# Gate products, q and k transposes, pooled products and output rows of an attention layer put in another order

## What was changed

The 24 gate products are issued on VectorE after the norm of q and k and no longer before it. The 16 transposes of q and k are issued after the fourth of the five units of the projection, and ScalarE's copies of them follow that unit's. The pooled products come after the seventh head's product with v; three of the four mixing products come before the eighth head's, and the last after it. In the concatenated rows the pool half now stands first: the output weight's rows are rolled on the host to match, and the output projection waits for each half apart.

```diff
--- before.py
+++ after.py
@@ -1278,11 +1278,12 @@
                 product_tok("hy_in", (hT_hi, hT_lo), 2 * u, 2 * u)
                 if u == 0:
                     stack_sums("f", const("sum4", HEADS), HEADS)
-            pe.wait_ge(sem("qk_ready"), 1)
-            for i in range(4):
-                src = (q_tok, k_tok)[i // 2]
-                turn("qkT", i, [src[:, t, (2 * (i % 2) + c) * P:(2 * (i % 2) + c + 1) * P]
-                                for c in range(2) for t in range(NT)])
+                if u == 3:
+                    pe.wait_ge(sem("qk_ready"), 1)
+                    for i in range(4):
+                        src = (q_tok, k_tok)[i // 2]
+                        turn("qkT", i, [src[:, t, (2 * (i % 2) + c) * P:(2 * (i % 2) + c + 1) * P]
+                                        for c in range(2) for t in range(NT)])
 
             def logits(h):
 
@@ -1309,6 +1310,9 @@
                                    v_tok[:, k, cols], start=(k == 0), stop=(k == t), skip_group_check=True)
                 filled(mm, "att", 3 * h + 2)
 
+            def mixed_pool(g):
+                small_product("mix", g, pb("mix", g)[:, 0:T], [(pool_w[:, g, :], pooledT[:, g, :])])
+
             pe.wait_ge(sem("fgate"), 24)
             all_read(pe, "qkT", 4)
             logits(0)
@@ -1317,22 +1321,30 @@
             for h in range(FOX_H):
                 if h + 2 < FOX_H:
                     logits(h + 2)
+                if h == FOX_H - 1:
+                    all_read(pe, "pool", 4)
+                    for g in range(3):
+                        mixed_pool(g)
                 attended(h)
+                if h == FOX_H - 2:
+                    pe.wait_ge(sem("hy_params_in"), 64)
+                    for g in range(4):
+                        small_product("pool", g, pb("pool", g)[:, 0:T],
+                                      [(u_tok[:, j, g * P:(g + 1) * P], bands[:, j, g, :]) for j in range(NT)])
                 if h + 1 < FOX_H:
                     turn_weights(h + 1)
-            pe.wait_ge(sem("hy_params_in"), 64)
-            for g in range(4):
-                small_product("pool", g, pb("pool", g)[:, 0:T],
-                              [(u_tok[:, j, g * P:(g + 1) * P], bands[:, j, g, :]) for j in range(NT)])
-            all_read(pe, "pool", 4)
-            for g in range(4):
-                small_product("mix", g, pb("mix", g)[:, 0:T], [(pool_w[:, g, :], pooledT[:, g, :])])
+            mixed_pool(3)
             was_read(pe, "att", 3 * FOX_H - 1)
             turn_all("attT", att_tok, 4)
-            pe.wait_ge(sem("lo_catT"), 1)
-            all_read(pe, "attT", 2)
+
+            def half_of_catT(half):
+                if half:
+                    all_read(pe, "attT", 2)
+                else:
+                    pe.wait_ge(sem("lo_catT"), 1)
+
             for u in range(2):
-                product_tok("hy_out", (hT_hi, hT_lo), 2 * u, 2 * u)
+                product_tok("hy_out", (hT_hi, hT_lo), 2 * u, 2 * u, ready=half_of_catT)
             pe.wait_ge(sem("scaled"), 7)
             turn_tile("f0T", 0)
             pe.wait_ge(sem("f0_ready"), 1)
@@ -1933,8 +1945,9 @@
                 full(act, "hy_in", i)
                 step.read(fn(hy[i // 2][:, i % 2, :], pb("hy_in", i), ACT.Sigmoid if i // 2 == 3 else ACT.Copy),
                           "hy_in", i)
-            warm(ACT.Exp)
-            copy_units("qkT", 4, lambda i: buf(10)[:, i * 512:(i + 1) * 512])
+                if i == 7:
+                    warm(ACT.Exp)
+                    copy_units("qkT", 4, lambda i: buf(10)[:, i * 512:(i + 1) * 512])
             def turned_weights(h):
                 full(act, "att", 3 * h + 1)
                 if h >= 2:
@@ -1951,18 +1964,18 @@
                         accum_out=sml("sq", 1, 2 * h + 1)), "att_p")
                 if h:
                     turned_weights(h - 1)
-            turned_weights(FOX_H - 1)
             for g in range(4):
                 full(act, "pool", g)
                 step.read(fn(pooledT[:, g, :], pb("pool", g)[:, 0:T], ACT.Copy), "pool", g)
+            turned_weights(FOX_H - 1)
             for g in range(4):
                 full(act, "mix", g)
-                step.read(fn(catT[:, 4 + g, :], pb("mix", g)[:, 0:T], ACT.Copy, scale=p2("pool_scale", 4)[:, g:g + 1]),
+                step.read(fn(catT[:, g, :], pb("mix", g)[:, 0:T], ACT.Copy, scale=p2("pool_scale", 4)[:, g:g + 1]),
                           "mix", g)
-            fn(rbuf(4)[:, D:2 * D], buf(13)[:, D:2 * D], ACT.Copy).then_inc(sem("hi_catT"), 1)
+            fn(rbuf(4)[:, 0:D], buf(13)[:, 0:D], ACT.Copy).then_inc(sem("hi_catT"), 1)
             for i in range(2):
                 full(act, "attT", i)
-                fn(rbuf(4)[:, i * 512:(i + 1) * 512], pb("attT", i), ACT.Copy).then_inc(sem("hi_catT"), 1)
+                fn(rbuf(4)[:, D + i * 512:D + (i + 1) * 512], pb("attT", i), ACT.Copy).then_inc(sem("hi_catT"), 1)
             round_tiles("hy_out", 2, 3)
             round_tiles("ffn0", 0, 1)
             root(1, 0)
@@ -2612,11 +2625,6 @@
             dve.wait_ge(sem("f_ln"), 1)
             log1p_exp(sml("dA", 16), sml("dec", 16), sml("dec", 16, 16), sml("dec", 16, 32))
             step(stt(out=lf, in0=lf, scalar=0.0, in1=sml("dec", 16, 32), op0=ALU.min, op1=S))
-            for h in range(FOX_H):
-                lf0, lf1 = lf[:, h:h + 1], lf[:, FOX_H + h:FOX_H + h + 1]
-                step(ts(fgate[:, h, 0:P], gt, lf0, None, M), "fgate")
-                step(ts(fgate[:, h, P:2 * P], ones, lf1, None, M), "fgate")
-                step(ts(fgate[:, h, 2 * P:3 * P], gt, lf1, None, M), "fgate")
             rest_ahead("hy_in", 1, 10)
 
             qk = heads(buf(5))
@@ -2630,6 +2638,11 @@
             step(tt(qk, qk, spread(sml("rs", 32), HD), M))
             step(tt(qk[:, 0:16, :], qk[:, 0:16, :], rows(rows2[:, FOX_H:FOX_H + HD], 16), M))
             step(tt(qk[:, 16:32, :], qk[:, 16:32, :], rows(rows2[:, FOX_H + HD:FOX_H + 2 * HD], 16), M), "qk_ready")
+            for h in range(FOX_H):
+                lf0, lf1 = lf[:, h:h + 1], lf[:, FOX_H + h:FOX_H + h + 1]
+                step(ts(fgate[:, h, 0:P], gt, lf0, None, M), "fgate")
+                step(ts(fgate[:, h, P:2 * P], ones, lf1, None, M), "fgate")
+                step(ts(fgate[:, h, 2 * P:3 * P], gt, lf1, None, M), "fgate")
             rest_of_tiles("hy_in", 8, 9)
             rest_of_tiles("hy_out", 0, 1)
 
@@ -2664,9 +2677,9 @@
                 attend(h)
 
             dve.wait_ge(sem("hi_catT"), 1)
-            step(tt(rbuf(13)[:, D:2 * D], buf(13)[:, D:2 * D], rbuf(4)[:, D:2 * D].bitcast(F32), S), "lo_catT")
+            step(tt(rbuf(13)[:, 0:D], buf(13)[:, 0:D], rbuf(4)[:, 0:D].bitcast(F32), S), "lo_catT")
             for i in range(2):
-                at = slice(i * 512, (i + 1) * 512)
+                at = slice(D + i * 512, D + (i + 1) * 512)
                 dve.wait_ge(sem("hi_catT"), i + 2)
                 step.read(tt(rbuf(13)[:, at], pb("attT", i), rbuf(4)[:, at].bitcast(F32), S), "attT", i)
             rest_of_tiles("hy_out", 2, 3)
@@ -3003,7 +3016,7 @@
     hy = v["hy_w_in_2"][0]
     tok_tiles(hy[:, 0:4 * FOX_W])
     tok_tiles(hy[:, 4 * FOX_W + FOX_H:])
-    tok_tiles(v["hy_w_out_2"][0])
+    tok_tiles(np.roll(v["hy_w_out_2"][0], -FOX_W, axis=0))
 
     def ffn(i):
         cuts = [slice(b * F_E, (b + 1) * F_E) for b in range(D_FF // F_E)]
```

## The program it belongs to

```python
def _fox_pool_mixer(h, w_in, f_bias, q_gain, k_gain, pool_w, pool_scale, w_out):
    proj = h @ w_in
    q, k, v, og, f_logit, u = jnp.split(proj, SPLITS, axis=-1)
    q = _rmsnorm(heads(q), q_gain).transpose(0, 2, 1, 3)
    k = _rmsnorm(heads(k), k_gain).transpose(0, 2, 1, 3)
    v = heads(v).transpose(0, 2, 1, 3)
    log_f = jax.nn.log_sigmoid(f_logit + f_bias)
    cum = jnp.cumsum(log_f, axis=1).transpose(0, 2, 1)
    attn = _forgetting_attention(q, k, v, cum)      # softmax(q k / 8 + cum_q - cum_k, causal) v
    attn = attn * jax.nn.sigmoid(og)
    pool = _multiscale_causal_pool(u, pool_w, pool_scale)   # (band @ u) per group, @ pool_w, * scale
    return jnp.concatenate([attn, pool], axis=-1) @ w_out
```

## The kernel as it stood

| | |
|---|---|
| median of 3 runs | 1948.68 us (1945.17 to 1950.43) |
| the profiled execution | 1943.3 us, span 1941.5 us |
| mean granted TensorE clock | 0.957 |
| TensorE busy | 1770.4 us, 91% |
| VectorE busy | 917.8 us, 47% |
| ScalarE busy | 672.9 us, 35% |
| chain that ended last | PE 78%, DVE 9%, DMA 6%, ACT 3% |
| granted clock, 1170 to 1185 us | 1.00 |
| granted clock, 1191 to 1220 us | 0.73 |
| granted clock, 1220 to 1238 us | 0.81 |

### One profiled run, no edit

One profiled execution on the slowest core, in us unless ns is written; L12 is line 12 of the kernel. 1 busy time (PEld: TensorE's weight loads), 2 busy tenths in 40 slices (PEclk: granted clock), 3 DMA queues, 4 the chain that ended last, 5 costly groups with the idle time before them and its releaser, 6 DMA issues.

```text
span 1941.5 us, 29831 instructions
## 1 busy us (share of the span) xinstructions
PE 1770.4 (91%) x12438; PEld 1271.5 (65%) x12438; DVE 917.8 (47%) x1344; ACT 672.9 (35%) x950; POOL 499.5 (26%) x362
## 2 busy tenths in 40 slices
PE   5989999999769999999999589889997979969998
PEld 2889997795534444444444366668885749958887
DVE  4286623677712112121222665464456775765553
ACT  3454347442301112111111344444334443334342
POOL 1268887100133445454453100000000001400000
PEclk9999999999879999999999788889998989999999
DMA  8545551166599998979888532155444500023442
GB/s 357 183 151 181 195 178 63 66 239 255 237 426 423 419 381 326 393 297 421 354 333 350 205 110 107 55 200 189 180 181 144 194 22 25 4 87 147 180 178 102
DMA packets 64970, 414.41 MB, mean 213 GB/s; under 512 B 20612, under 2 KB 20628, under 8 KB 24528
## 3 DMA queue, kind: packets, MB, share of 16 engines
q0 software_dynamic: 37808, 218.05, 27.9%
q1 hardware_dynamic: 26624, 192.95, 26.6%
q10 hardware_dynamic: 416, 1.66, 0.2%
HBM read 550.99 MB, written 2.10 MB: 285 GB/s over the span
## 4 chain that ended last, share of the span: by engine, by line
PE 78%; DVE 9%; DMA 6%; ACT 3%; issue 3%; POOL 1%; DVEq 0%; POOLq 0%; ACTq 0%
PE ps L1063 12%; PE ps L804 10%; PE ps L805 10%; PE ps L806 10%; PE ps L1082 6%; PE ps L842 4%; PE ps L840 4%; PE ps L841 4%; PE ps L1096 3%; PE ps L858 2%; PE ps L1429 2%; PE ps L1049 1%; DMA ring<-in_moe_dn,arena 1%; DMA spare<-in_moe_gu,arena 1%; DMA arena<-in_moe_dn,arena 1%
## 5 line engine op out<-in xcount | busy, mean ns | idle before, releaser
L805 PE MATMUL ps<-ring_lo,arena_r 128*128 128x512 f32 x888 | 355.0, 400 | 0.0
L1063 PE MATMUL ps<-arena 128*32 128x512 f32 (+2 forms) x832 | 244.3, 601 | 6.9 <-DMA spare<-in_moe_gu,arena 4.2
L804 PE MATMUL ps<-arena_r 128*128 128x512 f32 x528 | 211.3, 400 | 9.7 <-DVE arena_r L2227 9.7
L842 PE MATMUL ps<-arena_r,ring_lo 128*128 128x256 f32 x768 | 217.5, 283 | 0.0
L806 PE MATMUL ps<-arena_r 128*128 128x512 f32 x528 | 207.4, 393 | 0.0
L1063 PE MATMUL ps<-ring,arena 128*32 128x512 f32 (+2 forms) x560 | 201.7, 601 | 3.0 <-DMA ring<-in_moe_gu,arena 1.0
L805 PEld LDWEIGHTS ps<-ring_lo,arena_r 128*128 128x128 f32 x888 | 171.0, 193 | 35.6
L2201 DVE TENSOR_TENSOR ring_lo<-ring,arena_r 128x2048 fp32r<-128x2048 f32 x66 | 150.7, 2291 | 77.5 <-ACT arena_r L1617 77.3
L1617 ACT ACTIVATE high<-ring 128x2048 fp32r<-128x2048 f32 x62 | 118.6, 1917 | 125.7 <-PE ps L840 64.8
L840 PE MATMUL ps<-arena_r,high 128*128 128x256 f32 x528 | 148.9, 282 | 3.0 <-DVE ring_lo L2201 1.3
L2573 DVE SCALAR_TENSOR_TENSOR arena<-ps,arena 128x256 f32<-128x256 f32 x38 | 18.4, 484 | 280.7 <-ACT arena L1741 280.7
(11 more groups left out here) (457 smaller groups left out, 3627.1 us busy)
## 6 DMA issues: line engine op xcount, KB each, us to landing
ring<-in_weights SPq DMA_DIRECT2D x183, 1024.0 KB, 4.8
arena<-in_ln POOLq DMA_DIRECT2D x2, 1024.0 KB, 7.4
arena<-in_lora POOLq DMA_DIRECT2D x1, 1152.0 KB, 5.4
arena<-in_x POOLq DMA_DIRECT2D x1, 1024.0 KB, 12.3
h_rows<-arena ACTq DMA_DIRECT2D x1, 1024.0 KB, 12.7
arena<-in_bands POOLq DMA_DIRECT2D x1, 1024.0 KB, 11.7
arena<-in_rw_kk_ka POOLq DMA_DIRECT2D x2, 512.0 KB, 7.4
arena<-in_rw_w0a POOLq DMA_DIRECT2D x1, 1024.0 KB, 4.8
```

What stands on the lines that cost most here:

```text
L804: head = pe.matmul(dst, hi, w, start=start, stop=False, skip_group_check=True)
L805: pe.matmul(dst, hi, rest, start=False, stop=False, skip_group_check=True)
L842: mm = pe.matmul(dst, rest, hi[:, k, :], start=False, stop=(k == count - 1))
L1063: mm = pe.matmul(pb("moe", mu("gu", i))[at, :], x_cols[:, k, at], gu_w[s % SETS][:, k * 512:(k + 1) * 512], start=(k == 0), stop=(k == KC ...
```

## Timing with the edit

The kernel now needs 0.7% less time.

The changed kernel took 1933.46 us (median of 9 runs, 1929.60 to 1941.72) against 1947.85 us for the kernel before beside it. The ratio is 0.993, 95% interval 0.9912 to 0.9949: about 13.6 us faster (0.007 x 1947.85).

What follows compares the result with a forecast made beforehand. TensorE bounds the stretch while weight-tile splits arrive in time, small attention steps in between. Gains 4.2 + 2.9 = 7.1, plus half of 5, less a little: about 8.5 us, giving 1940.2 us, 8 in 10 between 1933 and 1946.

Steps and rivals of the forecast that it cites:

- The gates moved off the third projection's split, and a new wait of 2.8 us ahead of the last projection: Projections: 7.7 us of gates go behind the q, k norm; 3.5 us wait goes, about 2.8 us wait comes.
- First logits 4.2 us earlier: Start of attention: first logits follow the last projection at once, near 1186.6 in place of 1190.81; gain 4.2 us.
- One chance in two that the first heads keep the full clock, worth 5 us: First 15 us of attention, before at half clock: dense projection ahead may keep clock up, some 5 us, half counted.
- the wait for the first softmax: First head of attention: a wait of over a microsecond remains, so the clock gain gets one chance in two.
- Output projection 2.9 us earlier by the pooled products among the heads: End of attention: 5.05 us of pooled products fill the last head's wait; output projection near 1237.6, not 1240.44; gain 2.9 us.
- "A little" off for what the clock may do later: Sum of the gains: a little less for later clock behaviour, leaving about 8.5 us.

## Afterwards

### Why the prediction was right, and what it sized wrong

The main cause of the gain, about 13.6 us of 1948 (ratio 0.993, 0.9912 to 0.9949), is that q and k are turned ahead of the last projection. The first logits then follow dense matmuls without the wait of 3.4 us for ScalarE's copies of the turned q and k, and TensorE keeps its full clock through the heads. That move alone made the kernel 7.8 us faster (ratio 0.9960, 0.9942 to 0.9978), and the heads, from the first logits to the seventh head's product with v, took 26.83 us at a granted clock of 1.00, where they took 32.89 us at 0.76. That it is the clock was shown by filling the wait with useless matmuls in the old order: the heads took 26.84 us. How much it is worth differs from trace to trace: in two other kernels that still waited, 3.23 us each, the half clock lasted about 14 and 10 us in place of 16, and the heads took 31.85 and 30.25 us. So the clock's share is between 3.4 and 6.0 us. The rest of the 13.6 us lies in the moved gates and pooled products once q and k are turned early; only traces show it, and 1.7 us of it stay open (below).

The forecast was 1940.2 us with a range of 1933 to 1946 and most of the chance on faster; measured were 1933.46 us, 0.46 us inside the edge, so that the range held it was close to luck. The direction and the mechanisms held, but the gain was 13.6 us (9.9 to 17.1) and not 8.5. Times from the anchor count from the add of the forget bias on VectorE, ahead of all that was moved. Point by point:

- **The gates moved off the third projection's split, and a new wait of 2.8 us ahead of the last projection.** Right: the wait of 3.5 us is gone, and one of 2.91 us stands ahead of the last projection, whose split starts 31.5 us after the add of the forget bias (30.4 before). With the gates moved alone, the kernel gained nothing (1.0011, 0.9997 to 1.0024), since the wait was 4.67 us there. In the full change the transposes of q and k fill part of it.
- **First logits 4.2 us earlier.** Right: 4.0 us, against the trace that it was worked out from. That trace was a good one for the kernel before: the half clock behind the third projection's wait of 3.5 us lasted 3.0 us in it, and about 6 us in four other kernels with the same wait, which costs some 1.4 us more.
- **One chance in two that the first heads keep the full clock, worth 5 us.** The chance was too low. They kept it, and in all five kernels without a wait ahead of the logits (the full change, three more with the transposes early, and the one with useless matmuls in the wait) the clock stayed at 0.98 to 1.00 through the heads. The 5 us were about right: 6.0 us in this pair of traces, 5.0 and 3.4 us against the two other kernels that waited. The doubt came from the wait for the first softmax. That wait was there, 1.15 us, and did not lower the clock. Entering only 2.5 us for it is about half of the 5.1 us by which the forecast fell short; with the whole 5 us it would have been 11.0 us, inside the measured interval.
- **Output projection 2.9 us earlier by the pooled products among the heads.** Mis-sized in this trace: from the seventh head's product to the output projection the full change is 4.6 us shorter. Moved alone, the pooled products brought 1.3 us there; with q and k turned early and the gates in their old place, and also with the gates behind the last projection's splits, they brought 2.9 us, the size forecast. In the full change they ran at full clock, 3.67 us instead of 5.05, and the granted clock was 1.00 over the whole stretch (0.80 before); in the other two it was 0.88, though their heads ran at full clock as well. The remaining wait of the output projection is for the split of the pool half, 2.37 us, in place of 4.00 us.
- **"A little" off for what the clock may do later.** The sum took off 1.1 us. There was nothing to take off: the stage behind the output projection's start was as long as before, 34.56 against 34.53 us.

Whether the parts add up is not settled. By the traces they shorten the stretch up to the feed-forward stage by 0.8 us (gates), 7.6 us (q, k) and 1.5 us (pool), 9.9 us in all, and together by 14.6 us. But all four are counted from the one good trace of the kernel before: were it 1.4 us longer, the gap of 4.7 us would be 1.9 us, about the 1.7 us by which the pooled products differ. The times do not decide either (8.4 us summed over the three parts against 13.6, where each figure has an interval of 2.6 to 4.2 us to either side). What the traces show is an effect behind the heads: 1.3 us with the pooled products alone, 2.9 us with q and k turned early as well. With the gates put back into the full change, 11.3 us were left. The new wait of the last projection cost 4.7 us at the first logits: with the splits ahead of the gates they started that much earlier, and 3.1 us of it reached the feed-forward stage.

The Trainium skill, "TensorE: Matmul & The Clock Gate", section "What's actually happening", says that the ratio which the gate's events record is 4/8 or 8/8 of the pulses and never one between. The traces agree: the same pair of gate matmuls takes 1.62 or 0.81 us, the two levels of 1.2 and 2.4 GHz, and a value such as 0.76 is a mean over a stretch that has both. The Trainium skill, "TensorE: Matmul & The Clock Gate", section "HAM oscillation — how this bites in real kernels", describes a like pattern from a kernel whose waits for data made each following group start slowly. Here the wait was for ScalarE's copies, and what followed was slow too; by that reading removing or filling the wait should be worth the slow work behind it, and the 26.83 and 26.84 us against 32.89 us (30.25 and 31.85 us in the two others that waited) bear it out.

What stays open: why the clock fell within the pooled products in two kernels (5.36 us: the full change with the gates put back, and with the gates behind the last projection's splits) and not in the full change (3.67 us), with 1.87 to 1.89 us of idle time ahead of the seventh head's product in all three. Some 1.7 us of the full change's gain hang on it, and no run isolated it. Open too is why the half clock behind one and the same wait of 3.5 us lasted 3 us in one trace and 6 us in four.

### What to carry to other kernels

Work that depends on a slow chain should be issued ahead of the last dense stretch that does not need it, so that its copies finish under that stretch; the gain is the wait plus the slow work that follows it, and here the second was as large as the first or larger (3.4 to 6.0 us against 3.4). When work is moved off a queue's critical place, look at who stands behind it in the new place: 24 small products moved from one split to another only moved the wait. Parts of a change that act on the same stage through the clock have to be tried together, since behind the heads the pooled products were worth 1.3 us alone and 2.9 to 4.6 us with the others. Before two traces are subtracted, look at how long each low clock lasted in them: the same wait in the same place was followed by 3 us of half clock in one trace and by 6 us in four.

### What the runs showed of the hardware that was not expected

The clock did not return as soon as TensorE was busy. In the kernel before, TensorE was busy 9.19 of 10 us and then 10.00 of 10 us after the wait of 3.40 us, and the granted clock was still 0.50 and 0.66 in the two stretches. The windows of the kernel before:

```profile
1190.00:1200.00 10.00, 9.19 (x22) 5.65 (x23) 3.14 (x8) 1.60 (x6) 0.00 (x0) 0.50 0.01 2
1200.00:1210.00 10.00, 10.00 (x41) 7.21 (x39) 4.61 (x14) 4.00 (x14) 0.00 (x0) 0.66 0.00 0
```

How long the low clock lasts behind one and the same wait differs between traces. Ahead of the third projection the kernel before waited 3.49 us:

```profile
1155.91 0.79 PE L804 MATMUL ps<-twin_r,arena_r 128*128 128x512 f32 x1 [3.49 <-DVE ring_lo L2201]
```

and TensorE, busy throughout, was at half clock for the first 3 us behind it and at full clock in the next 3:

```profile
1155.91:1158.91 3.00, 3.00 (x7) 2.42 (x8) 3.00 (x2) 0.00 (x0) 0.00 (x0) 0.50 0.24 98
1158.91:1161.91 3.00, 3.00 (x14) 2.41 (x14) 2.96 (x2) 0.00 (x0) 0.00 (x0) 1.00 0.02 5
```

The kernel with useless matmuls in the later wait, the same program up to there, waited 3.48 us and was at half clock for 6.1 us:

```profile
1163.21:1166.21 3.00, 3.00 (x7) 2.42 (x8) 3.00 (x2) 0.00 (x0) 0.00 (x0) 0.50 0.25 104
1166.21:1169.31 3.10, 3.10 (x8) 2.37 (x8) 3.06 (x2) 0.00 (x0) 0.00 (x0) 0.50 0.02 5
1169.31:1172.31 3.00, 3.00 (x14) 2.40 (x13) 2.93 (x3) 0.33 (x2) 0.00 (x0) 1.00 0.00 0
```

The other three with this wait (q and k turned early alone, pooled products alone, gates put back) had 5.9 to 6.1 us of it. Behind the wait for the copies of q and k the half clock lasted 16 us (before), about 14 us (pooled products alone) and about 10 us (gates alone).

The time at which this layer is reached varies from run to run by more than most of the effects above: the anchor came at 1140.05 us before, at 1146.34 us after, and at 1146.12 to 1151.84 us in the six other kernels, all of which are alike up to there. Two single profiles of this program can only be compared from a common anchor. From it, one trace still carries some 1.4 us of chance, and the medians can't tell parts under about 3 us: the intervals are 2.6 to 4.7 us to either side.
